# Routed experts on one Trainium2 core: the gate multiplied by its sigmoid ahead of the up products, activation and transposes in two halves

## The diff under test

The product of the three factors is made in another order. The gate is multiplied by its sigmoid as soon as both are there (gated), which no longer needs the up products. Behind the up products VectorE has two operations left, the clip and (up+1)*that, and it makes them in halves of 256 columns. Each half of 128x256 is transposed (two transposes) and copied by itself, the second half in the gate's bank 0. TensorE multiplies the first output chunk in two stretches: k 0 and 1 behind the first half's copy, k 2 and 3 behind the second's. Both halves' transposes stand ahead of the first output product in TensorE's order. A second part of 32 rows is one such piece, one of 64 rows two.

```diff
--- before.py
+++ after.py
@@ -2060,9 +2060,14 @@
         act_ = [work[:, D + 3 * NC * i + 2 * NC:D + 3 * NC * i + 3 * NC] for i in range(2)]
         hT = gsb_
         ysb = usb
-        GB, UB, YB, HB, XB = (0, 2), (1, 3), (4, 3), 5, 6
+        GB, UB, YB, HB, XB = (0, 2), (1, 3), (4, 3), (5, 0), 6
+        PIECE = NC // 2
+
+        def piece(x, q):
+            return x[:, q * PIECE:(q + 1) * PIECE]
 
         parts = [[(0, 64)] + ([(64, capacity(p) - 64)] if capacity(p) > 64 else []) for p in ORDER]
+        pieces = [sum(nrows // 32 for x in parts[0:i] for _, nrows in x[1:]) for i in range(NE + 1)]
         seconds = [sum(len(x) - 1 for x in parts[0:i]) for i in range(NE + 1)]
 
         w_loaded = [sem(f"w_loaded{i}") for i in range(9)]
@@ -2218,10 +2223,10 @@
                                                  ident[0:cap, 0:cap])
                     mm.then_inc(x_t, 1)
 
-                def transpose_act(i, nrows):
-                    nj = 8 * nrows // P
-                    for j in range(nj):
-                        mm = nc.tensor.transpose(bank[:, HB, j * P:(j + 1) * P], act_[i][:, j * P:(j + 1) * P], ident)
+                def transpose_act(i, q):
+                    for j in range(2):
+                        lo = (2 * q + j) * P
+                        mm = nc.tensor.transpose(bank[:, HB[q], lo:lo + P], act_[i][:, lo:lo + P], ident)
                     mm.then_inc(h_t[i], 1)
 
                 def into(b_, r0, nrows, c, w):
@@ -2233,11 +2238,11 @@
                                                   skip_group_check=True)
                     return mm
 
-                def out_of(i, nrows, c, w):
+                def out_of(i, nrows, c, w, ks=range(4)):
 
                     nj = 8 * nrows // P
                     hv = hT[i].rearrange("p (j m) -> p j m", j=4)
-                    for k in range(4):
+                    for k in ks:
                         kk = c % 2 * 4 + k
                         for tile, lo, width in tiles(nrows):
                             mm = nc.tensor.matmul(bank[tile, YB[i], 0:width], hv[:, kk % nj, kk // nj * nrows:(kk // nj + 1) * nrows],
@@ -2281,19 +2286,24 @@
                         transpose_rows(capacity(ORDER[s + 1]), 0)
                     if s == 0:
                         eng.wait_ge(dve_done, dv["slots2"])
-                    eng.wait_ge(act_ok[0], nth[0])
-                    transpose_act(0, 64)
+                    eng.wait_ge(act_ok[0], 2 * s + 1)
+                    transpose_act(0, 0)
                     if s + 1 < NE:
                         transpose_rows(capacity(ORDER[s + 1]), 1)
-                    eng.wait_ge(h_e[0], nth[0])
+                    eng.wait_ge(act_ok[0], 2 * s + 2)
+                    transpose_act(0, 1)
+                    eng.wait_ge(h_e[0], 2 * s + 1)
                     after(eng, y_out[0], s)
                     eng.wait_ge(w_loaded[placed(s, 4)], loads(s, 4))
-                    mm = out_of(0, 64, 4, w[4])
+                    out_of(0, 64, 4, w[4], range(2))
+                    eng.wait_ge(h_e[0], 2 * s + 2)
+                    mm = out_of(0, 64, 4, w[4], range(2, 4))
                     if last == 0:
                         mm.then_inc(w_used[4], 1)
                     else:
-                        eng.wait_ge(act_ok[1], nth[1])
-                        transpose_act(1, parts[s][1][1])
+                        eng.wait_ge(act_ok[1], pieces[s + 1])
+                        for q in range(parts[s][1][1] // 32):
+                            transpose_act(1, q)
                     eng.wait_ge(w_loaded[placed(s, 5)], loads(s, 5))
                     mm = out_of(0, 64, 5, w[5])
                     if last == 0:
@@ -2301,7 +2311,7 @@
                     bias(YB[0], 64, 2 * FF, one_hot).then_inc(y_done[0], 1)
                     if last:
                         nrows = parts[s][1][1]
-                        eng.wait_ge(h_e[1], nth[1])
+                        eng.wait_ge(h_e[1], pieces[s + 1])
                         for c in range(4, 6):
                             out_of(1, nrows, c, w[c]).then_inc(w_used[c], 1)
                         bias(YB[1], nrows, 2 * FF, one_hot).then_inc(y_done[1], 1)
@@ -2321,9 +2331,11 @@
                         if c % 2:
                             eng.wait_ge(hot2_ready, b + 1)
                             bias(b_[0], 64, col, hot2).then_inc(done[0], 1)
-                    eng.wait_ge(act_ok[0], b + (NE + 1))
-                    transpose_act(0, 64)
-                    eng.wait_ge(h_e[0], b + (NE + 1))
+                    eng.wait_ge(act_ok[0], b * 2 + (2 * NE + 1))
+                    transpose_act(0, 0)
+                    eng.wait_ge(act_ok[0], b * 2 + (2 * NE + 2))
+                    transpose_act(0, 1)
+                    eng.wait_ge(h_e[0], b * 2 + (2 * NE + 2))
                     eng.wait_ge(y_out[0], b + NE)
                     for c in range(4, 6):
                         eng.wait_ge(w_loaded[placed(NE, c)], b * 16 + loads(NE, c))
@@ -2346,10 +2358,9 @@
                     eng.wait_ge(gate_ok[i], nth)
                     nc.scalar.activation(act_[i][:, 0:width], gsb_[i][:, 0:width], ACT.Sigmoid, scale=1.702).then_inc(sig_ok[i], 1)
 
-                def copy_act(i, nrows, nth):
-                    width = D * nrows // P
+                def copy_act(i, q, nth):
                     eng.wait_ge(h_t[i], nth)
-                    nc.scalar.activation(hT[i][:, 0:width], bank[:, HB, 0:width], ACT.Copy).then_inc(h_e[i], 1)
+                    nc.scalar.activation(piece(hT[i], q), piece(bank[:, HB[q], :], q), ACT.Copy).then_inc(h_e[i], 1)
 
                 def store(i, nrows, nth, row):
                     width = D * nrows // P
@@ -2366,18 +2377,21 @@
                     nth = [s + 1, seconds[s] + 1]
                     for i, (_, nrows) in enumerate(parts[s]):
                         sigmoid(i, nrows, nth[i])
-                    copy_act(0, 64, nth[0])
+                    for q in range(2):
+                        copy_act(0, q, 2 * s + q + 1)
                     if s + 1 < NE:
                         copy_rows(capacity(ORDER[s + 1]), 2 * (s + 2))
                     if len(parts[s]) > 1:
-                        copy_act(1, parts[s][1][1], nth[1])
+                        for q in range(parts[s][1][1] // 32):
+                            copy_act(1, q, pieces[s] + q + 1)
                     for i, (r0, nrows) in enumerate(parts[s]):
                         store(i, nrows, nth[i], p * P + r0)
 
                 def body(b):
                     copy_rows(64, b * 2 + 2 * (NE + 1))
                     sigmoid(0, 64, b + (NE + 1))
-                    copy_act(0, 64, b + (NE + 1))
+                    for q in range(2):
+                        copy_act(0, q, b * 2 + (2 * NE + q + 1))
                     store(0, 64, b + (NE + 1), b * 64 + OVER_AT)
                 n = each_extra(eng, body)
                 eng.wait_ge(y_st[1], sum(16 * P // x[1][1] for x in parts if len(x) > 1))
@@ -2545,17 +2559,21 @@
                     eng.wait_ge(gate_done[i], nth)
                     nc.vector.tensor_scalar(gsb_[i][:, 0:width], bank[:, GB[i], 0:width], 7.0, None, ALU.min).then_inc(gate_ok[i], 1)
 
-                def activate(i, nrows, nth, stored_before):
+                def gated(i, nrows, nth):
                     width = D * nrows // P
-                    u, g, a = (x[i][:, 0:width] for x in (usb, gsb_, act_))
+                    eng.wait_ge(sig_ok[i], nth)
+                    nc.vector.tensor_tensor(act_[i][:, 0:width], act_[i][:, 0:width], gsb_[i][:, 0:width], ALU.mult).then_inc(mul_ok[i], 1)
+
+                def activate(i, pieces, nth, before_, stored_before):
+
                     eng.wait_ge(up_done[i], nth)
+                    eng.wait_ge(mul_ok[i], nth)
                     after(eng, y_st[i], stored_before)
-                    nc.vector.tensor_scalar(u, bank[:, UB[i], 0:width], 7.0, -7.0, ALU.min, ALU.max).then_inc(up_ok[i], 1)
-                    eng.wait_ge(up_ok[i], nth)
-                    nc.vector.scalar_tensor_tensor(out=u, in0=u, scalar=1.0, in1=g, op0=ALU.add, op1=ALU.mult).then_inc(mul_ok[i], 1)
-                    eng.wait_ge(mul_ok[i], nth)
-                    eng.wait_ge(sig_ok[i], nth)
-                    nc.vector.tensor_tensor(a, a, u, ALU.mult).then_inc(act_ok[i], 1)
+                    for q in range(pieces):
+                        u, a = piece(usb[i], q), piece(act_[i], q)
+                        nc.vector.tensor_scalar(u, piece(bank[:, UB[i], :], q), 7.0, -7.0, ALU.min, ALU.max).then_inc(up_ok[i], 1)
+                        eng.wait_ge(up_ok[i], before_ + (q + 1))
+                        nc.vector.scalar_tensor_tensor(out=a, in0=u, scalar=1.0, in1=a, op0=ALU.add, op1=ALU.mult).then_inc(act_ok[i], 1)
 
                 stored = [0, 0]
                 for s, p in enumerate(ORDER):
@@ -2566,9 +2584,11 @@
                         clip_gate(i, nrows, nth[i])
                     if s == 0:
```

(9 more changed lines are left out.)

## What the kernel has to compute

```python
def expert_block(args):
    e, tok, g = args
    xb = hf[tok]
    gu = xb @ w1[e] + b1[e]                       # 1024 -> 2048
    gate = jnp.minimum(gu[:, :D_FF], SWIGLU_LIMIT)
    up = jnp.clip(gu[:, D_FF:], -SWIGLU_LIMIT, SWIGLU_LIMIT)
    act = (up + 1.0) * gate * jax.nn.sigmoid(SWIGLU_ALPHA * gate)
    return (act @ w2[e] + b2[e]) * g[:, None]     # 1024 -> 1024
```

## The kernel as it stood

| | before |
| --- | --- |
| median of 3 runs | 3218.55 us (3214.56 to 3225.7) |
| profiled execution | 3219.14 us, span 3217.3 us |
| experts' products on TensorE | about 2203 to 3174 us of the span |
| gate and up products, L2231 | x4032, 610.1 us, mean 503 ns |
| output products, L2243 | x2016, 315.2 us, mean 514 ns |
| clip of the up products, L2553 | x49, 30.0 us, mean 613 ns |
| copy of the transposed activation, L2352 | x49, 26.3 us, mean 536 ns |
| weight loads of the experts, SyncE's queue | x192, 2048.0 KB each, 30.7 us from issue to landing (median) |

### Its profile

The page is one execution under the profiler, slowest core; times in us unless marked ns, Lnnn a source line. Parts: engine busy times, 40 slices in busy tenths (PEclk is TensorE's granted clock), DMA queues, the critical chain, the costliest instruction groups (busy, mean ns, idle before and its releaser), DMA issues. The chain is left out here.

```text
span 3217.3 us, 33268 instructions
## 1 busy us (share of the span) xinstructions
PE 2549.5 (79%) x12781; PEld 1193.2 (37%) x12781; DVE 1373.2 (43%) x3010; ACT 683.4 (21%) x1907; POOL 713.3 (22%) x632
## 2 busy tenths in 40 slices
PE   6987887477555858666788987869999999998994
PEld 3435333143111414322345766723333333333331
DVE  1935667656777776566444143141111111111113
ACT  1112223222223232354223161100000000000001
POOL 0201344334444443554431010200000000000002
PEclk9998998697777889887999998979999999999997
DMA  4217999999999999999996472179999999999996
GB/s 165 79 46 294 397 380 387 373 401 421 421 421 415 411 401 413 384 404 413 421 421 267 139 229 69 57 290 422 404 384 407 405 410 405 408 407 410 408 413 266
DMA packets 152529, 1099.44 MB, mean 342 GB/s; under 512 B 17744, under 2 KB 24400, under 8 KB 54608
## 3 DMA queue, kind: packets, MB, share of 16 engines
q0 software_dynamic: 79232, 556.31, 42.7%
q1 hardware_dynamic: 64848, 529.97, 41.5%
q10 hardware_dynamic: 8288, 11.02, 1.0%
HBM read 1065.77 MB, written 31.46 MB: 341 GB/s over the span
## 5 line engine op out<-in xcount | busy, mean ns | idle before, releaser
L1984 PE MATMUL banks<-arena,spare 128*64 128x512 f32 x2048 | 636.0, 755 | 432.6 <-ACT spare L1925 425.7
L1855 DVE SCALAR_TENSOR_TENSOR arena<-arena 128x1024 f32<-128x1024 f32 x512 | 626.6, 1227 | 444.5 <-DMA arena<-in_expert_uv,picked 444.0
L1746 POOL DMA_INDIRECT arena<-in_expert_uv,picked x512 | 582.7, 1138 | 931.6 <-PE banks L1984 705.9
L2231 PE MATMUL banks<-arena,aT 128*64 128x512 f32 (+1 forms) x4032 | 610.1, 503 | 17.7 <-DMA arena<-in_expert_w 14.1
L1984 PEld LDWEIGHTS banks<-arena,spare 128*64 128x64 f32 x2048 | 148.4, 161 | 840.1 <-ACT spare L1925 601.0
L2231 PEld LDWEIGHTS banks<-arena,aT 128*64 128x64 f32 (+1 forms) x4032 | 208.9, 125 | 393.0 <-issue 340.1
L2243 PE MATMUL banks<-arena,aT 128*64 128x512 f32 (+1 forms) x2016 | 315.2, 514 | 9.3 <-ACT aT L2352 9.0
L2546 DVE TENSOR_SCALAR aT<-banks 128x512 f32<-128x512 f32 (+1 forms) x49 | 30.1, 615 | 632.5 <-PE banks L2249 632.5
L2171 POOL DMA_INDIRECT picked<-moe_rows,extra x32 | 31.0, 970 | 1040.3 <-PE banks L2217 952.7
L1914 ACT ACTIVATE spare<-spare 128x2 f32<-128x2 f32 x256 | 52.0, 203 | 905.1 <-DVE arena L1855 904.8
L1142 PE MATMUL banks<-aT,arena 128*128 128x256 f32 x768 | 181.0, 394 | 1.6 <-DVE aT L1107 1.6
(11 more groups left out here) (308 smaller groups left out, 2090.2 us busy)
## 6 DMA issues: line engine op xcount, KB each, us to landing
arena<-in_expert_w SPq DMA_DIRECT2D x192, 2048.0 KB, 30.7
arena<-in_mid_w SPq DMA_DIRECT2D x58, 1024.0 KB, 8.9
arena<-in_w_q SPq DMA_DIRECT2D x8, 2048.0 KB, 13.6
expert_rows<-aT ACTq DMA_DIRECT2D x70, 128.0 KB, 8.9
arena<-in_expert_uv,picked POOLq DMA_INDIRECT x512, 12.4
expert_rows<-h SPq DMA_DIRECT2D x8, 1024.0 KB, 14.9
arena<-in_w_in SPq DMA_DIRECT2D x3, 2048.0 KB, 18.9
arena<-in_w_out SPq DMA_DIRECT2D x2, 2048.0 KB, 8.1
```

Source lines behind the costliest of these rows:

```text
L1746: eng.indirect_dma_start(places[place_of[n]], None, uv_rows, bass.IndirectOffsetOnAxis(ap=eidx[:, n:n + 1], axis=0))\
L1855: nc.vector.scalar_tensor_tensor(out=u, in0=u, scalar=1.0, in1=twice[tt % 2][:, n % 2, :], op0=ALU.mult, op1=ALU.mult, accum_out=dots[:, k ...
L1984: mm = nc.tensor.matmul(bank[g * HALF:(g + 1) * HALF, sum_bank[tt] + half, :], diag[:, (n + g) % NDIAG, :], places[place_of[n + g]][:, D + ...
L2231: mm = nc.tensor.matmul(bank[tile, b_, 0:width], xT[:, c % 2 * 4 + k, r0:r0 + nrows], w[:, k * D + lo:k * D + lo + width], start=c % 2 == ...
```

## On the chip

The edit hardly moved the run time (-0.25%).

The kernel after the change takes 3207.32 us (median of 15 runs, 3201.81 to 3219.98), the one before 3214.88 us (15 runs, 3206.34 to 3225.7). The ratio is 0.9975, 95% interval 0.9965 to 0.9986: 8 us less, between 4.5 and 11. The forecast was 5 us less.

The account below looks back on a forecast made before the run. The prediction took the weights' loads to bound the experts' stage. Gains of 3 to 4 us in early DMA gaps and 0.3 + 1.3 us behind the last chunk wait took about 5 us off 3218.55: 3213 us, range 3205 to 3219.

Parts of the forecast that it names:

- DMA is saturated over most of the stage: Experts' stage: DMA engines busy without a break (share 1.01 from 2700 to 2800 us), so TensorE done sooner waits longer.
- where DMA had gaps because slots came free late: Early, 2300 to 2400 us (DMA share 0.95, about 5 us): earlier frees close most gaps, gaining 3 to 4 us.
- the part behind the last wait: Behind the last wait for a chunk, at 3111 us: two places follow, gaining 0.3 + 1.3 us.
- TensorE's own saving: For TensorE alone, over all places: 15 x 1.3 + 17 x 0.3 = about 25 us.
- the added waits and the split chunk slow the 17 places with a second part: Rival: they cost TensorE 0.3 us more than the halves save in each, loads drift as much, giving about 3223 us.
- most of TensorE's saving comes through: Rival: in the experts' stage saturation isn't strict and most of the 25 us comes through, giving about 3198 us.

## Review

### Why the prediction was right, and where it was short

The main cause: the experts' stage is bounded by the loads of its weights, and the change saves time only where it isn't. With the loads cut to three quarters the change is worth 34.6 us (3197.71 to 3163.09), with the full loads 8 us (3214.88 to 3207.32, ratio 0.9975, 0.9965 to 0.9986). Over 2300 to 3200 us TensorE's wait for VectorE fell from 25.0 to 7.7 us and its wait for weights rose from 14.1 to 34.9 us. The change in the 21 places in the middle alone gave nothing (1.0008, 0.9998 to 1.0019), in the first nine and the last two alone everything (0.9974, 0.9964 to 0.9983).

Point by point:

- The forecast held that DMA is saturated over most of the stage, so that a TensorE that is done sooner waits longer for the same chunk. That was right. DMA's share was 1.01 at 407 and 408 GB/s in the stretch from 2700 to 2800 us in both kernels. The Trainium skill, page "HBM Reference", section "Specifications (TRN2)", has a core that streams alone at about 425 GB/s, bounded by its 16 DMA engines. The traces agree to within some per cent: over 100 us the stage's saturated stretches have 405 to 423 GB/s, and no window of 10 us has more than 437 in either kernel.
- It held that time is won in two places: where DMA had gaps because slots came free late, and behind the last wait for a chunk. The two places are right, by the run with the change in the first nine and the last two places alone. The size of the first, 3 to 4 us for most of the gaps closed, is less sure. From the first load's issue to the last one's the trace has 3.5 us less, but two traces with the same first 31 places differ by 1.7 us there (1033.8 us before, 1032.1 us with the change in the last place alone). The gaps ahead of 2400 us went from 5.4 to 3.1 us: under half of them closed, not most.
- It put the part behind the last wait at 1.6 us. This is the term that was mis-sized: from the last load's issue to the last output product the trace has 3.3 us less, and with the change in the last place alone the kernel took 3212.8 us, 0.999 of before (0.9981 to 0.9998). The sum had the waits alone. It left out that TensorE's granted clock fell to 1.2 GHz (0.50 of full speed) behind the old step's waits (2.24 us for VectorE, 0.69 us for ScalarE), and that 32 output products then took 8.78 us. The new step's waits are 0.98 and 0.36 us, the clock stays at 2.4 GHz, and the products take 7.09 us. The row with 8.78 us stood in the trace of before, beside rows with 7.09 us for the same 32 products.
- The same omission made TensorE's own saving too small: some 25 us were forecast, 34.6 us were measured with cut loads. With cut loads a place with 64 rows alone gives 1.44 us where the old step kept the clock, close to the 1.3 forecast, and 2.7 to 3.1 us in eight others, where its transposes or products ran in part at the lower clock; the clock fell in the last place too, so in nine of 15. A place with a second part gives 0.2 us. It did little harm to the forecast, because the weights took most of this back.
- The rivals: that the added waits and the split chunk slow the 17 places with a second part is refuted with cut loads (from the up products' bias to the output's bias 11.24 us against 11.46 us with the old step). That most of TensorE's saving comes through is refuted: 8 us came through of 34.6, and with the change in the 21 middle places alone nothing did (1.0008, 0.9998 to 1.0019).

Two parts of the change can be told apart. The reordered product alone took 3211.71 us (0.9987, 0.9978 to 0.9995), 4.2 us of the 8, with an interval of 1.6 to 7 us, and left the clock falling in the last place (products 8.61 us). Its trace accounts for 1.9 us only, 1.1 between the first and the last load and 0.8 behind it. The halves brought the rest, as the difference; no run had them alone. The Trainium skill, page "Perfetto Trace Analysis", section "Optimizing Scalar/DVE Operations", says that breaking up instructions of an unsaturated engine may let work be completed sooner if it causes bubbles elsewhere. The traces agree for the bubble: the new order brought TensorE's wait for VectorE from 1.75 to 1.03 us, and the halves from there to 0.50 us and the 0.35 us for the copy to none. But in 21 of 32 places the end of the bubble was worth nothing, as another wait stood behind it.

What stays open: no run had the change in the first nine places alone; that they are worth about 5 us follows from the run with both ends (8.4 us by its ratio) less the one with the last place (3.2 us), and each of these has an interval of some 3 us to either side. More continuous loading fits: in six kernels' traces the loads take 1026 to 1030 us plus the gaps, and the two kernels with the full change in the first nine places have gaps of 2.3 and 3.1 us, the other four 4.7 to 8.1 us. That is one trace of each, and it accounts for 2 to 3 of the 5 us. In the run with the 21 middle places two early places of the old step lost the clock, so up to 2.7 us could be hidden behind its zero (an estimate).

### What to carry to other kernels

Before a bubble is priced by its own length, look at whether the stage hangs on a loader that never rests (between 2400 and 2700 us TensorE waited for no weights before the change, and 4.4 us after it, so waits for the loader need not show yet): here a DMA share of 1.01, and loads that took 30.7 us from issue to landing where 8.5 us was enough with less to load. In such a stage only two stretches pay, the one where the loader has gaps and the one behind its last delivery, and a change to these places alone gives the whole gain. In the stretch behind the last delivery, price a wait of TensorE with the clock that follows it: compare the same group of matmuls behind short and long waits in the trace.

### What the hardware showed that was not expected

Short waits within an otherwise dense run of matmuls were enough to bring the granted clock down to 1.2 GHz for a short while. In the kernel before, in eight places besides the last, a wait of 1.75 or 1.76 us for VectorE was followed by transposes or products at the lower clock, and groups of 32 products took 7.89 to 8.78 us instead of 7.09. With the reordered product alone a still shorter wait did it in four places besides the last, 1.03 us and 0.35 us more for ScalarE's copy:

```profile
2466.43 0.66 PE L2224 MATMUL banks<-cst,aT 128*128 128x128 f32 x4 [1.03 <-DVE aT L2561]
...
2467.78 8.79 PE L2243 MATMUL banks<-arena,aT 128*64 128x512 f32 x32 [0.35 <-ACT aT L2352]
```

The granted clock was 0.51 from 2468 to 2470 us there. The length of the wait doesn't tell whether the clock falls. In the kernel before, four places with the same 1.75 or 1.76 us and two with 1.65 us (at 2265 and 2335 us) left the products at 7.09 us. With the change in the 21 middle places alone, the same two places, again with 1.65 us, had 8.78 us. In the kernel after, where VectorE's waits are 0.39 to 0.50 us and in the last place 0.98 and 0.36 us, no group of 32 output products took more than 7.32 us. The clock also fell behind waits for weights (16 products in 5.35 us instead of 3.65 behind 3.53 us of waiting in the kernel after). Where the loads set the pace that should cost little; no run has it alone.
